# Own tokens as 64 of each 512; the stick-breaking moved into the two projections

### Which function is being tuned?

```python
h = rmsnorm(x) ; q_sb,k_sb,v_sb,z_sb,q_dl,k_dl,v_dl,z_dl = split(h @ w_in, 8)   # 1024 -> 8 x 512, fp32
# mixer A, 8 heads: stick-breaking over 2048 prompt keys (strictly earlier ones),
# and for 4 decoded tokens over 64 pages of 128 cached keys
z = q_sb @ k_sb.T / 8 + bias[head]
log_1m = where(mask, log_sigmoid(-z), 0)
rest = reverse_cumsum(log_1m) - log_1m
o_sb = where(mask, exp(log_sigmoid(z) + rest), 0) @ v_sb
# mixer B, 8 heads: norm and partial rotation of q and k, three dilated windows
# (128,1), (512,4), (2048,16), combined by their denominators
q, k = rope(rmsnorm(q_dl)), rope(rmsnorm(k_dl))
o_dl = combine(attention over the three windows)
# merge: norm, silu(z) gates, w_out, residual, gated per-layer input
```

### What does the change do?

The own queries become 64 out of each 512 tokens, every second one of the last 128 (by a shift per core of the token stream). Mixer B then needs keys at only 12 tiles of 128 tokens instead of 16. The stage of stick-breaking is gone: the 64 pages run in 16 steps of 4 in slots between the units of projection A, and the own queries run in 32 steps (two halves of the heads times 16 key tiles) after the long units of projection B. The own steps have the keys on the partitions: the sums over later keys come from matmuls with triangular and strip constants, and no transposes are needed. Keys and values of A go through DRAM. Queries and keys of B are made token-major, normed and rotated with the tokens on the partitions, and then turned by transposes. The inputs are laid out so that a partition's part of a block is contiguous, and the copies of the window cache move from projection A to projection B. The output rows that went through DRAM before the merge stay on chip.

```diff
-OWN_AT = CORES - 1
...
+SPAN = SEQ // GROUPS
+GQ = SPAN // CORES
+OWN = GROUPS * GQ
+OWN_FROM = SPAN - P
 NO = OWN + DEC_S
-NK = SEQ + DEC_S
...
+KT = 3
+KTILES = GROUPS * KT
+NB_B = KTILES * P // BLK
+
...
     UNITS = [("q", 0, m) for m in range(PAIRS)] + [("z", 0, m) for m in range(PAIRS)]
     for i in range(1, NB + 1):
-        UNITS += [("k", i, m) for m in range(PAIRS)] + [("v", i, u) for u in range(PER)]
...
+        UNITS += [("k", i, m) for m in range(PAIRS)]
+        if i == 1:
+            UNITS.append(("s", 1, 0))
+        UNITS += [("v", i, u) for u in range(PER)]
...
+
+    SLOT = []
+    for u in range(NU):
+        SLOT += [(u, 0), (u, 1)] if UNITS[u][0] == "v" else [(u, 1)]
...
+    NC = P // C
+    NP = PAGES // NC
...
+    PAGE_FROM = NEW_AT + 3
...
+    def page_event(j):
+        return (j - PAGE_FROM) // 3, (j - PAGE_FROM) % 3
...
-                n = cols_of(i)
...
+                sp.dma_start(x[:, :, 0:x_cols(i)], src).then_inc(x_loaded, 16)
 
...
+            def gather(s):
+                if s >= 2:
+                    pool.wait_ge(av_done, s - 1)
+                for c in range(NC):
+                    at = PAGES - 1 - NC * s - c
+                    pool.indirect_dma_start(kv[:, s % 2, c, :], None, t["cache_kv"],
+                                            bass.IndirectOffsetOnAxis(ap=rows[:, at:at + 1], axis=0)).then_inc(kv_loaded[s % 2], 16)
+
...
+            def in_slot(j):
...
+                if r == 0 and 0 <= s <= NP:
+                    if s > 0:
+                        turn(s - 1)
+                    if s < NP:
+                        score(s)
+                if r == 1 and 1 <= s <= NP:
+                    weigh(s - 1)
+                if r == 2 and 0 <= s < NP:
+                    offset(s)
...
+    UNITS = [("q", 0), ("q", 1), ("q", -1), ("z", 0), ("z", 1), ("tq", 0), ("z", 2), ("tq", 1), ("z", 3), ("tq", -1), ("k", -1),
+             ("k", 0), ("k", 1), ("tk", -1), ("v", -1), ("tk", 0), ("v", 0), ("tk", 1), ("v", 1)]
+    for n in range(PER, KTILES, PER):
+        UNITS += [("k", n), ("k", n + 1), ("v", n), ("tk", n), ("v", n + 1), ("tk", n + 1)]
...
+    RING = 2
...
+    SB = [(e, kt) for e in range(2) for kt in reversed(range(TILES))]
+    NSB = len(SB)
+    RING_KV = 3
+    RING_E = 3
...
+    def q0_of(n):
+        return SB[n][1] // 4 * GQ
...
+    EARLY = 2
+    LONG = [u for u in range(NU) if kind_of(u)[0] != "t"]
+    places = [-1] * EARLY + LONG[0:NSB + 2 - EARLY]
+
+    def steps_after(u):
+        return [n for n in range(NSB + 2) if places[n] == u]
...
+            def load_kv(r):
+
+                e, kt = SB[2 * r]
+                b = kt // 2
+                if r >= RING_KV:
+                    sp.wait_ge(av_done, 2 * (r - RING_KV + 1))
+                sp.dma_start(kA[:, r % RING_KV, :, :], t["kA"][b, e]).then_inc(kv_loaded[r % RING_KV], 16)
+                rows = t["vA"][b * BLK:(b + 1) * BLK, e * BLK:(e + 1) * BLK].rearrange("(n p) c -> p n c", p=P)
+                sp.dma_start(vA[:, r % RING_KV, :, :], rows).then_inc(kv_loaded[r % RING_KV], 16)
+
...
+            def gain(u):
+
...
+                nc.gpsimd.tensor_tensor(rows, rows, g.unsqueeze(1).to_broadcast([p, H, DH]), ALU.mult).then_inc(gained, 1)
+
...
+            def head_sums(u):
...
+                    dve.wait_ge(taken_dve, c - 1)
...
+            def head_norm(u):
...
+                nc.vector.tensor_tensor(kn[0:p, c % KN, :].rearrange("p (h d) -> p h d", d=DH),
+                                        G[0:p, u % RING, :].rearrange("p (h d) -> p h d", d=DH),
+                                        hms[0:p, c % 2, :].unsqueeze(2).to_broadcast([p, H, DH]), ALU.mult).then_inc(taken_dve, 1)
+
...
+            def cut(n):
+                q = slice(q0_of(n), OWN)
+                dve.wait_ge(exp_done, n + 1)
+                e = E[:, n % RING_E, :, q]
+                nc.vector.tensor_scalar(e, e, BIG, None, ALU.min).then_inc(cut_done, 1)
+
+            def softplus(n):
+                q = slice(q0_of(n), OWN)
+                dve.wait_ge(ln_done, n + 1)
+                e = E[:, n % RING_E, :, q]
+                nc.vector.tensor_tensor(e, Z[:, n % 2, :, q], e, ALU.max).then_inc(sp_done, 1)
+
+            def split(n):
+                q = slice(q0_of(n), OWN)
+                e = E[:, n % RING_E, :, q]
+                dve.wait_ge(sp_done, n + 1)
+                if n > 0:
+                    dve.wait_ge(summed, n)
+                nc.vector.tensor_copy(s_hi[:, :, q], e).then_inc(s_hi_done, 1)
+                dve.wait_ge(s_hi_done, n + 1)
+                nc.vector.tensor_tensor(s_lo[:, :, q], e, s_hi[:, :, q].bitcast(F32), ALU.subtract).then_inc(s_lo_done, 1)
+
+            def earlier_sums(n):
+
+
+                if first(n):
+                    return
+                q = slice(seen(n), OWN)
+                dve.wait_ge(summed, n)
+                nc.vector.tensor_copy(c_hi[:, q], S[:, q]).then_inc(c_hi_done, 1)
+                dve.wait_ge(c_hi_done, c_steps(n))
+                nc.vector.scalar_tensor_tensor(out=c_mix[:, q], in0=c_hi[:, q].bitcast(F32), scalar=odd[:, 0:1], in1=S[:, q],
+                                               op0=ALU.mult, op1=ALU.subtract).then_inc(c_done, 1)
...
+            def exp(n):
+                q = slice(q0_of(n), OWN)
...
+                nc.scalar.activation(E[:, n % RING_E, :, q], Z[:, n % 2, :, q], ACT.Exp).then_inc(exp_done, 1)
+
+            def ln(n):
...
+                nc.scalar.activation(e, e, ACT.Ln, bias=1.0).then_inc(ln_done, 1)
...
+            def weights(n):
...
+                act.wait_ge(summed, n + 1)
+                nc.scalar.activation(E[:, n % RING_E, :, q], Z[:, n % 2, :, q], ACT.Exp).then_inc(a_done, 1)
...
+            def turn(u):
...
+                pe.wait_ge(roped, c + 1)
+                for a in range(PAIRS):
+                    tr = nc.tensor.transpose(G[:, u % RING, a * p:(a + 1) * p], kn[0:p, c % KN, a * P:(a + 1) * P], ident[0:p, 0:p])
+                tr.then_inc(u_done, 1)
...
+            def score(n):
+                e, kt = SB[n]
...
+                pe.wait_ge(kv_loaded[r], 32 * (group_of(n) // RING_KV + 1))
+                if n >= 2:
+                    pe.wait_ge(a_done, n - 1)
+                else:
...
+                    out = Z[:, b, 2 * h:2 * h + 2, q]
+                    heads = b_mix[:, 4 * e + 2 * h:4 * e + 2 * h + 2].unsqueeze(2)
+                    nc.tensor.matmul(out, strip_r[:, 0, :], heads.to_broadcast([P, 2, OWN - q0_of(n)]), start=True, stop=False,
+                                     skip_group_check=True)
+                    if diagonal(n):
...
+                    for h in range(2):
+                        rows = slice(h * DH, (h + 1) * DH)
+                        mm = nc.tensor.matmul(Z[:, b, 2 * h + i, q], kA[rows, r, i, kt % 2 * P:(kt % 2 + 1) * P], qA[rows, 2 * e + i, q],
+                                              start=False, stop=True, skip_group_check=True)
+                mm.then_inc(scored, 1)
+
+            def sums(n):
+                b, q = n % 2, slice(q0_of(n), OWN)
+                pe.wait_ge(s_lo_done, n + 1)
+                for s in (s_hi, s_lo):
+                    for h in range(2):
+                        mm = nc.tensor.matmul(Z[:, b, 2 * h:2 * h + 2, q], upto_r[:, :], s[:, 2 * h:2 * h + 2, q], start=False, stop=False,
+                                              skip_group_check=True)
+                if not first(n):
+                    pe.wait_ge(c_done, c_steps(n))
+                    for x in range(4):
+                        mm = nc.tensor.matmul(Z[:, b, x, seen(n):OWN], strip_r[:, x, :], c_mix[:, seen(n):OWN], start=False, stop=True,
+                                              skip_group_check=True)
+                if SB[n][1] > 0:
+                    for x in range(4):
+                        mm = nc.tensor.matmul(S[32 * x:32 * x + 32, q], minus[:, :], E[:, n % RING_E, x, q], start=first(n), stop=False,
+                                              skip_group_check=True)
+                mm.then_inc(summed, 1)
+
+            def weigh(n):
+                e, kt = SB[n]
+                r, q = group_of(n) % RING_KV, slice(q0_of(n), OWN)
+                pe.wait_ge(a_done, n + 1)
+                if first(n) and e > 0:
+                    pe.wait_ge(o_copied, e)
+                for i in range(2):
+                    for h in range(2):
+                        mm = nc.tensor.matmul(O[h * DH:(h + 1) * DH, i, q], vA[:, r, kt % 2, i * P + h * DH:i * P + (h + 1) * DH],
+                                              E[:, n % RING_E, 2 * h + i, q], start=(first(n) and i == 0), stop=(kt == 0),
+                                              skip_group_check=True)
+                mm.then_inc(av_done, 1)
+
+            def step(n):
+                if n < NSB:
+                    score(n)
+                if 0 < n <= NSB:
+                    sums(n - 1)
+                if n >= 2:
+                    weigh(n - 2)
+
```

(323 more changed lines are left out.)

1737 lines of the change are left out of this document (876 added, 861 removed).

### Where does the old version spend its time?

How to read it: one execution, slowest core, us unless ns; L and a number is a source line. 1 busy time by engine, 2 the same in 40 slices (tenths; PEclk the granted TensorE clock), 3 DMA queues, 4 the chain that set the end, 5 groups by cost and what they waited for, 6 DMA issues and landing times. The chain is left out here.

```text
span 957.8 us, 15913 instructions; the slowest of 8 cores (903.5 to 957.8 us)
## 1 busy us (share of the span) xinstructions
PE 767.1 (80%) x6413; PEld 597.8 (62%) x6413; DVE 492.8 (51%) x729; ACT 364.8 (38%) x699; POOL 227.4 (24%) x220
## 2 busy tenths in 40 slices
PE   2697578987797577887778379999999995996787
PEld 1696477876694233433334378888888872454787
DVE  5472643233312445565658457664444424885773
ACT  5361212212110333454446366444444431342663
POOL 0000000000001413333330033454455433660000
PEclk9899689988899677998889699999999997898899
DMA  6756445543611975455550774533335108641841
GB/s 182 176 132 32 89 99 110 108 37 81 149 66 44 296 286 177 157 196 173 180 177 2 233 192 121 62 93 78 72 39 107 39 22 273 224 173 31 290 154 46
DMA packets 59513, 124.50 MB, mean 130 GB/s; under 512 B 4776, under 2 KB 29096, under 8 KB 58672
## 3 DMA queue, kind: packets, MB, share of 16 engines
q1 hardware_dynamic: 50224, 89.93, 37.7%
q0 software_dynamic: 9216, 33.56, 10.4%
HBM read 112.40 MB, written 20.49 MB: 139 GB/s over the span
## 5 line engine op out<-in xcount | busy, mean ns | idle before, releaser
L666 PE MATMUL proj_G<-proj_hi,proj_w_hi 128*128 128x256 f32 (+1 forms) x640 | 192.3, 301 | 19.7 <-DVE proj_w_lo L357 15.4
L666 PE MATMUL proj_G<-proj_hi,proj_w_lo 128*128 128x256 f32 (+1 forms) x640 | 187.4, 293 | 0.0
L666 PE MATMUL proj_G<-proj_lo,proj_w_hi 128*128 128x256 f32 (+1 forms) x640 | 187.1, 292 | 0.0
L666 PEld LDWEIGHTS proj_G<-proj_hi,proj_w_hi 128*128 128x128 f32 x640 | 129.0, 202 | 23.7 <-issue 14.3
L666 PEld LDWEIGHTS proj_G<-proj_hi,proj_w_lo 128*128 128x128 f32 x640 | 129.3, 202 | 0.9
L666 PEld LDWEIGHTS proj_G<-proj_lo,proj_w_hi 128*128 128x128 f32 x640 | 128.7, 201 | 0.0
L666 PE MATMUL proj_G<-proj_w_hi,proj_hi 128*128 128x512 f32 (+1 forms) x272 | 107.7, 396 | 0.0
L666 PE MATMUL proj_G<-proj_w_hi,proj_lo 128*128 128x512 f32 (+1 forms) x272 | 107.3, 394 | 0.0
L666 PE MATMUL proj_G<-proj_w_lo,proj_hi 128*128 128x512 f32 (+1 forms) x272 | 107.2, 394 | 0.0
L886 POOL DMA_INDIRECT sb_kv<-in_cache_kv,sb_rows x64 | 64.5, 1008 | 117.0 <-PE sb_OS L1125 88.8
L322 POOL COPY own_T<-kT 128x128 f32<-128x128 f32 x16 | 13.6, 849 | 278.0 <-ACT kT L557 277.4
(11 more groups left out here) (220 smaller groups left out, 1507.0 us busy)
## 6 DMA issues: line engine op xcount, KB each, us to landing
proj_w_in<-in_w_in SPq DMA_DIRECT2D x64, 256.0 KB, 6.2
proj_x<-in_x_keys SPq DMA_DIRECT2D x14, 1024.0 KB, 13.0
scratch_v<-v_out SPq DMA_DIRECT2D x32, 256.0 KB, 6.0
sb_v<-scratch_v SPq DMA_DIRECT2D x4, 1024.0 KB, 10.8
dil_v<-scratch_v SPq DMA_DIRECT2D x4, 1024.0 KB, 15.4
merge_w_in<-in_w_out SPq DMA_DIRECT2D x8, 512.0 KB, 5.9
merge_w_in<-in_w_ple_gate SPq DMA_DIRECT2D x8, 512.0 KB, 4.7
out_k_win_kept<-in_cache_k_win SPq DMA_DIRECT2D x7, 512.0 KB, 14.2
```

The lines of the kernel that those rows point to most:

```text
L666: mm = nc.tensor.matmul(out, lhs, rhs, start=(k == 0 and p == 0), stop=(k == KC - 1 and p == 2))
```

### What were the times without the change?

| | before |
|---|---|
| median of 3 executions | 986.76 us (981.19 to 995.57) |
| span of the profiled execution, slowest core | 957.8 us |
| PE busy | 767.1 us, 80% |
| VectorE / ScalarE / GpSimd busy | 492.8 / 364.8 / 227.4 us |
| moved by DMA | 124.50 MB, mean 130 GB/s |

### What was predicted before the run?

PE was taken to set the pace in projection B and nearly so in stick-breaking. 958 - 233 - 36 + 110 + 25 - 5 = 819 us of span, with 29 us 848; predicted 845 us, between 795 and 905.

### Faster or slower?

New time over old: 0.954, so faster.

The changed kernel takes 938.6 us (median of 6 executions, 931.12 to 944.47) against 985.75 us (6 executions of before beside them). The ratio is 0.954, with a 95% interval of 0.945 to 0.964: 4.6% faster, where 845 us, 14% faster, had been forecast. The profiled execution has a span of 929.3 us on its slowest core.

What follows compares the result with a forecast made beforehand.

Steps and rivals of the forecast that it cites:

- projection A was counted as unchanged: Projection A with the returned page work: stays at 303 us, much of that work fitting into PE's waiting time.
- The forecast's own price for them: Page work in projection A: 18.3 + 15.4 us of matmuls, with transposes and sums some 40 us.
- The route to no gain: In-order PE waits in 48 steps for VectorE, ScalarE and a load: 144 us more, about 990 us; slower by over 2%: 0.02.
- Projection B: Projection B: minus 36 us for its blocks, plus 110 for the own steps, plus 25 for waits and a slower start.
- the own steps: Projection B: 32 own steps return, at an estimated 3.4 us each, so 110 us.
- some waits: Projection B: 25 us added for waits of the chain and a slower start with a small weight ring.
- the projection's matmuls: Projection B: six blocks instead of eight, about 190 us where the old work came to about 226, minus 36.
- Dilated with merge: Dilated and merge stages: stay, less 5 us for the round trip of the output.
- The allowance between span and timed median: Whole kernel: 29 us added to the 819 us span, as the timed median lies above the profiled span.

### Why was the prediction wrong?

The main cause is that PE, TensorE's matmuls, waits for the pages it scores. In projection A each set of four pages was gathered only after the step before had been weighed, two units before it was wanted, and the load took longer than that: 62.5 us of waits in 14 steps. With all gathers running but PE waiting for the first set alone, the kernel took 848.2 us instead of 938.6, and A 304 us instead of 389. Fetching the same pages earlier, keys as soon as a set had been scored and values as soon as it had been weighed, removed the wait and brought A to 307 us on core 0. The kernel then took 877.3 and 877.8 us, because cores 4 to 7 gained less than cores 0 to 3, and why is open.

**The step that failed: projection A was counted as unchanged, its page work hidden in time that PE spent waiting.** A went from 284 to 389 us. Three things made up the difference.

- *The old wait was not there to be filled.* Before, PE waited 53.4 us for the sums of the token norms; in the changed kernel it waits 1.2 us for them. The change itself had removed it, not the page work: with only two of the sixteen page steps left, that wait was 5.5 us, and A took 258 us. So A without pages came out about 32 us shorter than before (258 less two steps of 3.2 us is 252, against 284). The old wait was at its root a wait for the token loads, which feed the squares that the sums are made of. ScalarE's squares, before and changed:

```profile
L515 ACT ACTIVATE proj_sq<-proj_x 128x2048 f32<-128x2048 f32 (+1 forms) x8 | 15.3, 1914 | 106.9 <-DMA proj_x<-in_x_keys 106.9
...
L615 ACT ACTIVATE zq<-projA_x 128x2048 f32<-128x2048 f32 (+1 forms) x8 | 15.3, 1912 | 1.6 <-DMA projA_x<-in_x_first 1.0 <-DMA projA_x<-in_x_keys_a 0.6
```

  In A, a token load of 1 MB landed 14.7 us after its issue before (median) and 7.5 us in the changed kernel. Whether the contiguous input or the moved window copies did this was not tried apart. The forecast had noted that A loses these copies, and yet counted on the wait that hung on the token loads.
- *The page work came on top.* Fourteen page steps cost 44 us of A between the run with two steps (258 us) and the one with all steps and most gathers left out (302 us); 40.5 of them are PE at work (276.3 against 235.7 us busy). All sixteen are then about 50 us. The forecast's own price for them, 40 us, was low by a fifth.
- *A new wait.* From 304 us with nobody waiting to 389 us as changed is 85 us. Of these 62.5 are the waits themselves. The rest, about 22 us, goes with the clock: PE was busy for 300.6 us against 278.9 us with the same 2123 matmul instructions, and the granted clock over A was 0.88 against 0.95. In the trace, the granted clock was 1.00 from 243.7 to 253.5 us, a wait of 2.98 us at its end included, and 0.58 in the 3.8 us after it (253.6 to 257.4 us); matmuls of 256 columns started 0.21 us apart there and 0.12 us apart once it was back at 1.00.

As a sum from A before: 284 - 32 + 52 + 85 = 389 us, where 32 is what A gained without pages and 52 what is left for the page work and its traffic (304 - 252).

**The route to no gain was named, but not priced into the forecast.** It said that PE works in order and that 48 steps would wait inside it for VectorE, ScalarE and a load, at 3 us each. For the 16 page steps this is what happened, at 62.5 / 14 = 4.5 us a wait; the 32 own steps in B waited 44 us in 13 pieces, not 96. To price it, the page step's lead had to be set against its load: 2 MB per set and a lead of two units of some 3 us, against a load that took 9.5 us in the changed kernel. In the kernel before, PE shows no wait for a gather, so its rows gave no warning.

**Projection B came out as summed up.** It was forecast at 253 - 36 + 110 + 25 = 352 us, for eight blocks become six, the own steps and some waits, and took 357. The parts fit as well. PE was busy for 235.3 us in B before; less 36 and plus 110 that is 309, and 311.5 were measured: 194 for the projection's matmuls (190 forecast) and 117 for the own steps (110 forecast). PE was idle for 17.7 us before; plus 25 that is 43, and 45.5 were measured, nearly all in waits of three kinds (17.3 for the scores' buffer, 13.8 for the split sums, 13.0 once for the first values). In the steady part 993 matmul instructions took 160 us at full clock with PE busy for 158.9. Stick-breaking and B took 486 us together before (233 + 253), and take 407 us now with the page work of A (357 + about 50). How much of that is due to the keys on the partitions, and how much to the smaller number of key tiles, no run takes apart.

**Dilated with merge came out as forecast, but not for the reason given**: 169 less 5 us for the round trip of the output, and it took 164. Merge, where that round trip ended, took 77 us before and after. The dilated stretch went from 92 to 87 us: its matmuls took 61.9 us instead of 72.3, while the wait for its constants grew from 8.4 to 17.5 us. That the sum is right to the microsecond is luck.

**The allowance between span and timed median was too large.** 29 us were added to the span, as for the kernel before; the timed median of the changed kernel lies 9 us above the span of its profile. That hid 20 us of the error: the span itself was forecast at 819 us and is 929.

### What carries over to other kernels?

When work that needs loads is woven into another stage in small steps, set for each step the time between the moment that frees its buffer and the moment of use against the load's time from first issue to landing, under the traffic of that stage. If the lead is shorter, PE waits in order and the host stage pays, with the clock on top. Here no buffer had to be added to lengthen the lead: each part of a buffer was freed at its own last use, keys after scoring and values after weighing, which took A from 389 to 307 us on core 0; cores 4 to 7 gained less. And idle time of the old schedule is only room for new work if the change does not itself remove what caused it.

### What was not expected of the hardware?

Doubling the traffic beside TensorE cost 2 us in 300: with 190 GB/s instead of 94 GB/s A took 304 us against 302. Four gathers of 512 KB were issued within 4.6 us and had landed 9.5 us after the first issue; with a token load of 1 MB beside them it was 15.0 us. After the wait of 8.95 us the granted clock was 0.50 from 277.4 to 281.3 us, where matmuls of 512 columns started 0.43 us apart, and 1.00 from 282 us on, where they started 0.23 us apart. The Trainium skill, TensorE: Matmul & The Clock Gate, section What's actually happening, names two levels of the clock, 1.2 and 2.4 GHz. The trace agrees: 512 columns in 0.43 us are 1.2 GHz, and 0.23 us is near the 0.21 us of 2.4 GHz.
